# A linear attention block moved ahead of the attention values in a two-layer trunk, with the mixer's order and PSUM banks dealt anew

## The diff under test

The GLA block becomes block 4 and the attention values block 5. TensorE, between the halves of block 5: gate sums (the per-chunk ones now in bank 7), transposes of the GLA queries (bank 5), transposes of the weights of query tile 0, then the scores of tile 1, which wait for both gate exponentials. The outer products go into the second half of block 5, between its second and third chunk. In the mixer: transposes of the weights of tile 1, GLA output, values of both tiles, then the three groups of transposes. ScalarE loads the square-root table with a one-column root behind the exponentials; it squares the GLA output into a buffer of its own. VectorE's decayed keys (`faded_keys`) and scan (`states`) move into block 5, the row maxima of tile 1 stand on either side of a low part, and the taps that are left come behind all low parts of attention and GLA. The output projection begins with the GLA chunks of the first two tiles; mean and variance come one after the third and one after the fourth part. The banks of the values and of their transposes are 2, 3 and 4, 5. Lines cut from the diff are marked, and its indentation is shortened.

```diff
@@ -52,7 +52,7 @@
...
-IN_BLOCKS = [(C_A, C_DQ), (C_DQ, C_DK), (C_DK, C_DV), (C_GR, D_IN), (C_DV, C_GQ), (C_GQ, C_GR)]
+IN_BLOCKS = [(C_A, C_DQ), (C_DQ, C_DK), (C_DK, C_DV), (C_GR, D_IN), (C_GQ, C_GR), (C_DV, C_GQ)]
@@ -198,6 +198,8 @@
...
         on, osq = z[:, 0, C_DQ:C_DK], z[:, 1, C_DQ:C_DK]
+        gla_sq = z[:, 1, C_DK:C_DV]
+        aT_of = lambda t, kt: aT[:, kt, :] if t else ysq[:, :, :].rearrange("p j n -> p (j n)")
...
@@ -325,7 +327,7 @@
...
         MIX_TILES = ((0, 1), (1, 1), (0, 0), (1, 0))
-        O_BANK, OT_BANK = (4, 6), (3, 4)
+        O_BANK, OT_BANK = (2, 3), (4, 5)
@@ -538,9 +540,11 @@
...
                                  scale=1.0 / TAU).then_inc(gexp_ready, 1)
-            nc.scalar.activation(decay[:, :], ps[:, 5, SEQ:SEQ + 4], ACT.Exp, scale=1.0 / TAU).then_inc(gexp_ready, 1)
+            nc.scalar.activation(decay[:, :], ps[:, 7, 0:4], ACT.Exp, scale=1.0 / TAU).then_inc(gexp_ready, 1)
+            nc.scalar.activation(gqT[:, :], ps[:, 5, SEQ:2 * SEQ], ACT.Copy, scale=GLA_DK ** -0.5).then_inc(gqT_copied, 1)
...
             exps(l, 1)
+            link(nc.scalar.activation(o_std[:, 0:1], eps_t[:, 0:1], ACT.Sqrt))
@@ -584,7 +588,7 @@
...
         act.wait_ge(aT_ready, TT * l + t + 1)
-        nc.scalar.activation(aT[:, kt, :], ps[:, (4, 0)[t] + kt, :], ACT.Copy).then_inc(aT_copied, 1)
+        nc.scalar.activation(aT_of(t, kt), ps[:, (4, 0)[t] + kt, :], ACT.Copy).then_inc(aT_copied, 1)
@@ -604,23 +608,20 @@
...
 def mixer(l):
-    act.wait_ge(gqT_ready, l + 1)
-    nc.scalar.activation(gqT[:, :], ps[:, 2, 0:SEQ], ACT.Copy, scale=GLA_DK ** -0.5).then_inc(gqT_copied, 1)
+    probs_T(l, 1)
+    act.wait_ge(go_ready, l + 1)
+    nc.scalar.activation(gla_sq, ps[:, 7, :], ACT.Square).then_inc(gsq_ready, 1)
     o_square(l, 0)
-    probs_T(l, 1)
+    act.wait_ge(gss_ready, l + 1)
+    nc.scalar.activation(g_std, g_ss, ACT.Sqrt, bias=eps_t[:, 0:1], scale=1.0 / GLA_DV).then_inc(gstd_ready, 1)
...
     o_split(l, 0)
-    act.wait_ge(osq_ready, 2 * HEADS * (l + 1))
-    act.wait_ge(go_ready, l + 1)
-    nc.scalar.activation(osq[:, :], ps[:, 7, :], ACT.Square).then_inc(gsq_ready, 1)
-    o_split(l, 1)
-    act.wait_ge(gss_ready, l + 1)
-    nc.scalar.activation(g_std, g_ss, ACT.Sqrt, bias=eps_t[:, 0:1], scale=1.0 / GLA_DV).then_inc(gstd_ready, 1)
...
                          scale=vcol[:, l, V_GLA:V_GLA + 1]).then_inc(mixhi_ready, 1)
+    o_split(l, 1)
@@ -933,7 +934,7 @@
...
-TAPS_FIRST, TAPS_SECOND = (0, 8, 8, 4, 8, 2), (0, 10, 0, 5, 0, 4)
+TAPS_FIRST, TAPS_SECOND = (0, 8, 8, 4, 8, 4), (0, 10, 0, 5, 0, 4)
@@ -945,8 +946,11 @@
...
         if b == 5:
-            row_max(l, 1)
+            faded_keys(l)
+            row_max(l, 1, (0,))
         split_lo(dve, c + 3)
+        if b == 5:
+            row_max(l, 1, (1,))
@@ -963,6 +967,7 @@
...
             differences(l, 1)
+            states(l)
@@ -982,9 +987,9 @@
...
-def row_max(l, t):
+def row_max(l, t, groups=range(1)):
     n = P * (t + 1)
-    for c in range(t + 1):
+    for c in groups:
@@ -1039,24 +1044,23 @@
...
-def mixer(l, n):
+def faded_keys(l):
...
     dve.wait_ge(gexp_ready, 2 * l + 2)
-    dve.wait_ge(z_ready, 8 * l + 8)
+    dve.wait_ge(z_ready, 8 * l + Z_DONE[4])
...
                                 None, ALU.mult).then_inc(kx_ready, 1)
-    o_sums(l, 0)
-    taps(l, n, n + 2)
-    n += 2
+
+def states(l):
...
                 state[:, c:c + 2, :] if c == 0 else kv[:, :, :],
-                ps[:, 3 - c // 2, :].rearrange("p (j n) -> p j n", j=2),
+                ps[:, 4 + c // 2, :].rearrange("p (j n) -> p j n", j=2),
@@ -1066,29 +1070,27 @@
...
             dve.wait_ge(state_ready, 3 * l + c)
-        if c == 1:
-            o_scale(l, 0)
-        if c == 2:
-            o_sums(l, 1)
-    taps(l, n, n + 1)
-    o_scale(l, 1)
-    taps(l, n + 1, n + 2)
-    lower_o(l, 0, 0)
...
+
+def mixer(l, n):
+
+    heads = lambda a: a.rearrange("p (j n) -> p j n", n=GLA_DV)
     dve.wait_ge(gsq_ready, l + 1)
-    heads = lambda a: a.rearrange("p (j n) -> p j n", n=GLA_DV)
-    nc.vector.tensor_reduce(g_ss, heads(osq[:, :]), AX.X, ALU.add).then_inc(gss_ready, 1)
-    lower_o(l, 1, 1)
-    taps(l, n + 2, n + 4)
+    nc.vector.tensor_reduce(g_ss, heads(gla_sq), AX.X, ALU.add).then_inc(gss_ready, 1)
+    o_sums(l, 0)
...
                                  g_inv.rearrange("p (j o) -> p j o", o=1).broadcast_to([P, 8, GLA_DV]), ALU.mult))
+    o_scale(l, 0)
...
                             ALU.mult).then_inc(gon_ready, 1)
-    taps(l, n + 4, 2 * TAPS)
-    lower_mix(l, 2, slice(6, 8), ps[:, 6, :].rearrange("p (j n) -> p j n", j=2), vcol[:, l, V_GLA:V_GLA + 1])
+    o_sums(l, 1)
+    o_scale(l, 1)
+    lower_o(l, 0, 0)
+    lower_mix(l, 1, slice(6, 8), ps[:, 6, :].rearrange("p (j n) -> p j n", j=2), vcol[:, l, V_GLA:V_GLA + 1])
+    lower_o(l, 1, 2)
+    taps(l, n, 2 * TAPS)
@@ -1498,7 +1500,8 @@
...
             columns(T_IN[l] + 2 * b + half, None, 2 * (b % 2), c1 - c0, half, lambda k: x_parts(q, k),
-                    (lambda: norm_T(3, 1)) if l and b == 0 and half == 0 else None)
+                    (lambda: norm_T(3, 1)) if l and b == 0 and half == 0 else
+                    (lambda: outer(l)) if b == 5 and half == 1 else None)
@@ -1549,17 +1552,31 @@
...
                 pe.wait_ge(la_ready, l + 1)
+                pe.wait_ge(exp_ready, 2 * HEADS * (TT * l + 1))
...
                 for t in range(TT):
-                    ins = nc.tensor.matmul(ps[:, 5, SEQ + 2 * t:SEQ + 2 * t + 2], log_a[:, t, :],
-                                           cst[:, K_HALF:K_HALF + 2], start=True, stop=True)
+                    nc.tensor.matmul(ps[:, 7, 2 * t:2 * t + 2], log_a[:, t, :],
+                                     cst[:, K_HALF:K_HALF + 2], start=True, stop=True)
+                pe.wait_ge(z_ready, 8 * l + Z_DONE[4])
+                for t in range(TT):
+                    ins = transpose(ps[:, 5, SEQ + t * P:SEQ + (t + 1) * P], z[:, t, C_GQ:C_GK])
                 ins.then_inc(rev_ready, 1)
-                pe.wait_ge(z_ready, 8 * l + Z_DONE[4])
-                pe.wait_ge(exp_ready, 2 * HEADS * (TT * l + 1))
+                probs_T(l, 0)
+                pe.wait_ge(gexp_ready, 2 * l + 2)
                 scores(l, 1)
-                probs_T(l, 0)
+
+def outer(l):
+
+    pe.wait_ge(kx_ready, 2 * l + 2)
+    pe.wait_ge(gqT_copied, l + 1)
+    pe.wait_ge(aT_copied, 3 * l + 1)
+    for t in range(TT):
+        for half in range(2):
+            ins = nc.tensor.matmul(ps[:, 4 + t, half * 256:half * 256 + 256], kx_half[:, t, half, :],
+                                   z[:, t, C_GV:C_GR], start=True, stop=True)
+        ins.then_inc(kv_ready, 1)
@@ -1591,7 +1608,7 @@
...
         for kt in range(t + 1):
-            ins = nc.tensor.matmul(ps[:, O_BANK[t], i * DV:(i + 1) * DV], aT[:, kt, i * P:(i + 1) * P],
+            ins = nc.tensor.matmul(ps[:, O_BANK[t], i * DV:(i + 1) * DV], aT_of(t, kt)[:, i * P:(i + 1) * P],
@@ -1603,22 +1620,7 @@
...
 def mixer(l):
-    values(l, 0)
...
-
-    pe.wait_ge(z_ready, 8 * l + 8)
-    for t in range(TT):
-        ins = transpose(ps[:, 2, t * P:(t + 1) * P], z[:, t, C_GQ:C_GK])
-    ins.then_inc(gqT_ready, 1)
-    pe.wait_ge(kx_ready, 2 * l + 2)
-    pe.wait_ge(gqT_copied, l + 1)
-    for t in range(TT):
-        for half in range(2):
-            ins = nc.tensor.matmul(ps[:, 3 - t, half * 256:half * 256 + 256], kx_half[:, t, half, :],
-                                   z[:, t, C_GV:C_GR], start=True, stop=True)
-        ins.then_inc(kv_ready, 1)
-    values(l, 1)
-    o_T(l, 0)
@@ -1626,6 +1628,11 @@
...
     ins.then_inc(go_ready, 1)
+    pe.wait_ge(z_ready, 8 * l + 8)
+    values(l, 0)
+    values(l, 1)
+    o_T(l, 0)
+    gla_T(l)
@@ -1681,19 +1688,17 @@
...
                 ins = products(ps[:, 2 * b + t, :], x_hi[:, k, t * P:(t + 1) * P], x_lo[:, k, t * P:(t + 1) * P],
-                               wh[:, kk, :], wl[:, kk, :], k == 4, k == 1)
+                               wh[:, kk, :], wl[:, kk, :], k == 6, k == 1)
...
     pe.wait_ge(mixlo_ready, 4 * l + 2)
-    part(0, (0, 1))
-    gla_T(l)
-    part(1, (0,))
+    part(0, (2, 3))
+    part(1, (2, 3))
+    pe.wait_ge(mixlo_ready, 4 * l + 3)
+    part(0, (0, 1)).then_inc(tile_used, 1)
     mean(l)
-    part(1, (1,))
+    part(1, (0, 1)).then_inc(tile_used, 1)
     variance(l)
-    pe.wait_ge(mixlo_ready, 4 * l + 3)
-    part(0, (2, 3)).then_inc(tile_used, 1)
-    part(1, (2, 3)).then_inc(tile_used, 1)

```

More of the change, by code:

```diff
@@ L262, in build @@
         on_ready, onT_ready = sem("on_ready"), sem("onT_ready")
-        gzT_ready, gzT_copied, gqT_ready, gqT_copied = sem("gzT_ready"), sem("gzT_copied"), sem("gqT_ready"), sem("gqT_copied")
+        gzT_ready, gzT_copied, gqT_copied = sem("gzT_ready"), sem("gzT_copied"), sem("gqT_copied")
         gpre_ready, gbias_ready = sem("gpre_ready"), sem("gbias_ready")
```

## What the kernel has to compute

```python
cum = jnp.cumsum(log_a, axis=2); tot = cum[:, :, -1]
kv = jnp.einsum('bnchk,bnchv->nbhkv', kc * jnp.exp(tot[:, :, None] - cum), vc)
state = d[..., None] * state + kv_c          # scan over the chunks, d = exp(tot)
o = rmsnorm(jnp.einsum('bnchk,nbhkv->bnchv', qc, states), norm_g) * silu(r)
h = h + jnp.concatenate([y_conv, y_diff, y_gla], axis=-1) @ w_out[i]
```

## Baseline

| | |
|---|---|
| median of 3 runs | 1501.11 us (1500.45 to 1502.75) |
| the profiled execution's own time | 1500.83 us |
| its span, first to last instruction | 1499.0 us |
| TensorE busy (share of the span) | 1464.6 us (98%) |
| VectorE busy | 1207.4 us (81%) |
| ScalarE busy | 1010.6 us (67%) |
| mean granted TensorE clock | 0.989 |

### Profiler output for the unedited kernel

The page is one execution under the profiler, slowest core; times in us unless marked ns, Lnnn a source line. Parts: engine busy times, 40 slices in busy tenths (PEclk is TensorE's granted clock), DMA queues, the critical chain, the costliest instruction groups (busy, mean ns, idle before and its releaser), DMA issues. The chain is left out here.

```text
span 1499.0 us, 19386 instructions
## 1 busy us (share of the span) xinstructions
PE 1464.6 (98%) x6781; PEld 1211.0 (81%) x6781; DVE 1207.4 (81%) x983; ACT 1010.6 (67%) x917; POOL 13.3 (1%) x25
## 2 busy tenths in 40 slices
PE   8989999999988999999999999999999999999997
PEld 6868888877877788888888888888888888888885
DVE  6886554556887888988898898898898889889885
ACT  6656344366656677777777777777777776777775
POOL 3000000000000000000000000000000000000000
PEclk9989999999989999999999999999999999999999
DMA  9514555544414799999999999999999989999980
GB/s 352 201 56 172 193 196 180 188 164 170 170 56 169 256 364 373 367 360 380 338 354 375 367 357 379 355 349 364 373 369 357 378 337 356 371 373 356 379 310 29
DMA packets 61757, 434.38 MB, mean 290 GB/s; under 512 B 7250, under 2 KB 7448, under 8 KB 9880
## 3 DMA queue, kind: packets, MB, share of 16 engines
q1 hardware_dynamic: 60328, 431.13, 76.1%
q0 software_dynamic: 1248, 2.69, 0.5%
q10 hardware_dynamic: 144, 0.07, 0.0%
HBM read 432.80 MB, written 1.05 MB: 289 GB/s over the span
## 5 line engine op out<-in xcount | busy, mean ns | idle before, releaser
L312 DVE TENSOR_TENSOR w_lo<-raw,w_hi 128x2048 fp32r<-128x2048 f32 x409 | 929.3, 2280 | 191.6 <-ACT w_hi L306 190.1
L306 ACT ACTIVATE w_hi<-raw 128x2048 fp32r<-128x2048 f32 x409 | 780.4, 1910 | 292.2 <-PE ps L323 291.9
L321 PE MATMUL ps<-w_hi,x_hi 128*128 128x512 f32 (+1 forms) x1184 | 468.8, 396 | 9.6 <-DVE x_lo L1034 3.3
L323 PE MATMUL ps<-w_hi,x_lo 128*128 128x512 f32 (+1 forms) x1184 | 460.7, 389 | 0.0
L322 PE MATMUL ps<-w_lo,x_hi 128*128 128x512 f32 (+1 forms) x1184 | 460.4, 389 | 0.0
L321 PEld LDWEIGHTS ps<-w_hi,x_hi 128*128 128x128 f32 x1184 | 224.2, 189 | 55.5 <-issue 5.2
L323 PEld LDWEIGHTS ps<-w_hi,x_lo 128*128 128x128 f32 x1184 | 224.0, 189 | 46.8
L322 PEld LDWEIGHTS ps<-w_lo,x_hi 128*128 128x128 f32 x1184 | 224.3, 189 | 43.0
L321 PE MATMUL ps<-w_hi,ff_hi 128*128 128x512 f32 x528 | 205.6, 389 | 1.4 <-DVE ff_lo L1200 1.4
L323 PE MATMUL ps<-w_hi,ff_lo 128*128 128x512 f32 x528 | 205.6, 389 | 0.0
L322 PE MATMUL ps<-w_lo,ff_hi 128*128 128x512 f32 x528 | 205.4, 389 | 0.0
(11 more groups left out here) (248 smaller groups left out, 835.8 us busy)
## 6 DMA issues: line engine op xcount, KB each, us to landing
raw<-moe_w_gu_d SPq DMA_DIRECT2D x224, 1024.0 KB, 4.8
raw<-moe_w_down_d SPq DMA_DIRECT2D x112, 1024.0 KB, 5.0
raw<-ffn_w_gu_d SPq DMA_DIRECT2D x22, 1024.0 KB, 4.8
raw<-w_in_d SPq DMA_DIRECT2D x18, 1024.0 KB, 4.8
raw<-ffn_w_down_d SPq DMA_DIRECT2D x11, 1024.0 KB, 4.7
raw<-w_out_d SPq DMA_DIRECT2D x8, 1024.0 KB, 4.8
raw<-ple_w_gate_d SPq DMA_DIRECT2D x8, 1024.0 KB, 5.8
raw<-w_in_d SPq DMA_DIRECT2D x4, 544.0 KB, 8.7
```

The costliest lines, as they stand in the source:

```text
L306: nc.scalar.activation(w_hi[:, c % SPLIT, 0:w], raw[:, c % RING, 0:w], ACT.Copy).then_inc(hi_ready, 1)
L312: nc.vector.tensor_tensor(w_lo[:, c % SPLIT, 0:w], raw[:, c % RING, 0:w], w_hi[:, c % SPLIT, 0:w].bitcast(F32), ALU.subtract).then_inc(lo_ ...
L321: nc.tensor.matmul(acc, xh, wh, start=start, stop=False)
L323: return nc.tensor.matmul(acc, xl, wh, start=False, stop=stop)
```

## Forecast, written ahead of the run

TensorE, busy 98% of the span, was taken as the bound. Layer 0's 12.25 and layer 1's 11.35 us make 23.6 on 1500.83; with the runs' median 0.3 above, 1524.5 us, 8-in-10 range 1511 to 1530.

## Timing with the edit

Slower: a run takes 1.5% more time than it did.

The changed kernel takes 1523.8 us (median of 4 runs, 1521.14 to 1524.15) against 1500.78 for the kernel before beside it; the ratio is 1.0149, with a 95% interval of 1.0137 to 1.0162. The profiled execution's span is 1522.4 us against 1499.0. It became slower, by 23.4 us of span.

A forecast was written before the change was run, and what follows sets the result against it.

The forecast's parts named there:

- Both waits: TensorE waiting for VectorE's first differences in block 5 (some 4 us, layer 1: 3) and conv's lower part (some 4).
- Step 1: Block 5 up to its last product: exposed wait, half-clock scores and outer products, 9.3 us later in layer 0, 8.4 layer 1.
- T0: The start of the first instruction behind block 5's last product; forecast 9.3 us later in layer 0, 8.4 in layer 1.
- The cover of the gate exponentials: Block 5: the second gate exponential, which the scores wait for, was put over a microsecond ahead, so no cost.
- The first rival: Block 5: the clock comes back during the scores, 4 us less per layer, 1516 us; chance 0.12.
- Step 2: T0 to the first output product: one ScalarE and VectorE chain of 10.15 us instead of 12.5, 2.35 us saved.
- Step 3: First output product to the conv channels' products: only 12 products follow the variance, 21.5 us against 17.9, +3.6.
- The half clock behind it: Output projection, after TensorE's wait for conv's lower part: clock at 0.50, +1.7 us per layer (0 to 3.4).
- The clock never falling: Block 5 and output part: the clock stays up, block costs 3.1 and 2.2 us, total +4.4, 1505 us; chance 0.05.
- the not-slower case: At both waits VectorE's results come 4.2 and 4.4 us earlier, -1.5 per layer at most, 1499 us; chance 0.05.

The follow-up runs named there:

- each part alone in the kernel before: Kernel before with tile 0 weight transposes ahead of tile 1 scores: 1513.3 us; kernel before with mean and variance behind output projection's third and fourth parts: 1513.7 us.
- each undone in the changed one: Changed kernel with scores ahead of the transposes again, gate sums in bank 4: 1511.3 us; changed kernel with mean and variance one part earlier: 1515.6 us.
- the single exchange: Kernel before with two calls exchanged, transposes of the tile 0 weights ahead of the scores of tile 1: 1513.3 us.
- the control: Kernel before with ten products of zeros in mixer pauses, 4 ahead of the wait for the states, 6 behind the last transposes: 1501.9 us.

## Review

### Where the prediction held, and where its terms were off

**The sum.** 23.6 us forecast, 23.4 of span measured; layer 0 12.25 against 12.4 (the offset at which layer 1 is entered), layer 1 11.35 against 11.0. Both waits, their places and their causes are shown from both sides: each part alone in the kernel before costs 12.1 and 12.5, each undone in the changed one, the second not wholly, gives 12.5 and 8.2. That the sum came within 0.2 us is in part luck. Single terms missed by up to 1.8 us, and their errors cancelled; the medians differ by 23.0, and single runs of either kernel by 3 us and more.

**Step 1.** T0 9.3 later in layer 0 and 8.4 in layer 1; measured 9.6 and 7.6. By terms in layer 0: the start of the transposes 4.43 (4.45), the scores +2.8 (+3.1), the outer products 1.75 (1.75), and +0.8 on the products and -0.2 on the transposes from the clock, where I had put 0. In layer 1 the scores cost only +1.35 (8.36 against 7.01), because the clock fell after they had begun: one half took 2.43 at first. That is the term that was mis-sized most, 3.1 against 1.35. The wait itself was forecast at 4.15 us and is 2.5 in the profile. TensorE came 1.5 us later to it, as its clock was at 0.50 in block 4 in that execution; the differences end when they end, so the transposes start at the forecast's time all the same (79.06). With the clock up in block 4 the wait is 4.12 in the same code, and 4.49 in the single exchange. The cover of the gate exponentials was mis-stated: I put them over a microsecond ahead. They come behind ScalarE's rounding of a tile, which waits for TensorE to use up a buffer; with TensorE later they end at 79.24, 0.4 ahead of the scores in layer 0, and in layer 1 TensorE waits 0.5 for them.

**Why the scores are slow.** The prediction put both halves at half clock because TensorE had been still before them. The size was about right in layer 0, and the run with zeros ahead of the transposes shows the cause. The first rival, the clock coming back in the scores, is refuted: from 81 to 89 the clock is 0.50 with TensorE busy throughout. The Trainium skill (TensorE: Matmul & The Clock Gate, Part 1: The HAM clock gate) says that the throttled state is the default and activity releases it. The trace agrees for the 128x512 products from 89.25 on, behind which the clock is at 1.00 from 94. Through the score products ahead of them it stayed at 0.50 for 9 us.

**Step 2.** 2.35 saved by forecast, 2.9 in each layer measured: the chain is 9.6 us instead of 10.15. The states held nothing up, as forecast, with a cover of 1.35 us (they end at 98.16 and are asked for at 99.51) where 0.8 was forecast.

**Step 3.** +3.6 forecast, +3.1 in layer 0 and +4.5 in layer 1 (456.75 to 479.16, where the output products began at 0.50 for longer). The chain behind the variance was put at 6.9 us and is 6.9 (122.21 to 129.12), the wait at 4.4 and is 4.19. The half clock behind it was put at 1.7 per layer; the products behind it took 2.5 us longer in layer 0 (129.17 to 134.43 for 12 of them, against 12 at 0.227) and 1.7 in layer 1. Filling the wait took 4.5 us off the span of the profiled execution, and 2.7 off the median of the runs, whose single times lie 3 us apart.

**The other rivals.** The clock never falling (1505) and the not-slower case did not come; the latter would have needed VectorE's results 4 us earlier, and both came where its program order puts them.

### What to carry to other kernels

When an in-order engine is the bound, moving a consumer ahead of independent work exposes the wait which that work used to cover: here one exchange of two calls, with the same instructions, cost 12 us. Count what stands behind a long chain on the other engines (here 36 products behind the variance, then 12, against 6.9 us) before moving its start. A long pause costs TensorE twice, once as time and once as clock. At two places here the second part came back with products of zeros into a free bank that end before the awaited value comes; in the pauses of the kernel before they gained nothing.

### What the runs showed of the hardware

Eight 128x512 products of zeros in a 2.5 us pause kept the granted clock at 1.00, and the scores behind them took 1.99 per half instead of 3.7. Ahead of that run I had expected the score products to run at half clock either way. And the clock fell at different places in different executions of the same code: at 64 to 66 it was 1.00 in the profile of the kernel before and 0.50 in that of the control, and 0.50 in the profile of the changed kernel and 1.00 in that of the run with the conv wait filled, each time with the same instructions up to there. In six of the twelve profiles it fell at this place. The medians of the kernel before in the three sets of runs (1501.24, 1501.21, 1500.57) agree within 0.7 us, single runs reach from 1496 to 1504.
